# Spilled down-projection operands, a reordered output projection, and cache token sums taken by 0/1 matmuls

**Profiler page.** One profiled execution on the slowest core, in us unless ns is written; L12 is line 12 of the kernel. 1 busy time (PEld: TensorE's weight loads), 2 busy tenths in 40 slices (PEclk: granted clock), 3 DMA queues, 4 the chain that ended last, 5 costly groups with the idle time before them and its releaser, 6 DMA issues.

```text
span 1596.0 us, 28892 instructions
## 1 busy us (share of the span) xinstructions
PE 1380.2 (86%) x11068; PEld 938.7 (59%) x11068; DVE 1017.4 (64%) x1623; ACT 666.0 (42%) x1491; POOL 675.7 (42%) x598
## 2 busy tenths in 40 slices
PE   6498997887899879979794999999999999787866
PEld 3244553544444446644343888888888888566655
DVE  5799994795787546665554455555555546377863
ACT  5233324655677446662333444444444433122222
POOL 2244433785677410012533344444444414534453
PEclk9799997988999999989997999999999999899988
DMA  9666643000000267753111111111111154413352
GB/s 377 218 220 200 210 147 114 1 1 1 1 2 1 107 255 293 286 159 106 70 42 33 54 53 53 53 53 53 53 53 53 53 145 135 133 43 109 91 198 113
DMA packets 130164, 173.05 MB, mean 108 GB/s; under 512 B 4395, under 2 KB 109327, under 8 KB 127815
## 3 DMA queue, kind: packets, MB, share of 16 engines
q1 hardware_dynamic: 118495, 104.65, 20.8%
q0 software_dynamic: 11520, 67.11, 12.0%
q10 hardware_dynamic: 56, 0.01, 0.0%
HBM read 157.67 MB, written 18.50 MB: 110 GB/s over the span
## 4 chain that ended last, share of the span: by engine, by line
PE 16%; DVE 15%; issue 12%; DMA 10%; ACT 7%; POOL 3%; DVEq 1%; SPq 1%; ACTq 0%; POOLq 0%
PE psum L1959 6%; DMA arena<-in_w_up 3%; DMA arena<-in_w_gate 3%; DVE arena L2376 3%; PE psum L1927 2%; ACT arena L2135 2%; DMA arena<-in_cache_kv_sel,sel_idx 2%; DVE arena L2418 2%; DVE arena L2494 2%; PE psum L1221 2%; ACT arena L2265 2%; PE psum L1233 2%; DVE arena L2517 1%; DVE arena L2522 1%; DVE arena L2515 1%
## 5 line engine op out<-in xcount | busy, mean ns | idle before, releaser
L1959 PE MATMUL psum<-arena 128*128 128x272 f16 x5544 | 666.7, 284 | 70.3 <-DVE arena L2494 36.0
L1959 PEld LDWEIGHTS psum<-arena 128*128 128x128 f16 x5544 | 549.2, 99 | 186.5 <-DVE arena L2494 40.1
L2376 DVE SCALAR_TENSOR_TENSOR arena<-arena 128x512 f16<-128x512 f32 x154 | 138.4, 929 | 171.4 <-ACT arena L2135 171.4
L2879 PE MATMUL psum<-arena 128*128 128x512 f16 (+1 forms) x768 | 153.0, 360 | 0.0
L2646 POOL DMA_INDIRECT arena<-in_cache_kv_cmp,cmp_idx x64 | 85.4, 1334 | 140.2 <-DVE arena L2810 100.9
L1131 POOL TENSOR_TENSOR arena<-arena 128x768 f32<-128x768 f32 (+3 forms) x96 | 131.2, 1380 | 5.0
L1000 ACT ACTIVATE arena<-psum,arena 128x384 f32<-128x384 f32 (+3 forms) x192 | 104.7, 553 | 55.9 <-DVE arena L1044 25.9
L2494 DVE SCALAR_TENSOR_TENSOR arena<-arena 128x1408 f16<-128x1408 f32 x28 | 64.9, 2319 | 88.5 <-ACT arena L2265 88.5
L2879 PEld LDWEIGHTS psum<-arena 128*128 128x128 f16 x768 | 76.2, 99 | 72.6 <-issue 4.3
L1927 PE MATMUL psum<-arena 128*128 128x512 f16 (+1 forms) x432 | 101.7, 398 | 16.1 <-POOL arena L1802 15.9
L2135 ACT ACTIVATE arena<-arena 128x512 f16<-128x512 f32 x154 | 89.4, 624 | 44.5 <-DMA arena<-in_w_up 28.7
(11 more groups left out here) (310 smaller groups left out, 2011.4 us busy)
## 6 DMA issues: line engine op xcount, KB each, us to landing
arena<-in_w_down SPq DMA_DIRECT2D x40, 704.0 KB, 6.1
arena<-in_w_gate SPq DMA_DIRECT2D x22, 512.0 KB, 4.9
arena<-in_w_up SPq DMA_DIRECT2D x22, 512.0 KB, 5.0
arena<-in_x_prompt SPq DMA_DIRECT2D x16, 512.0 KB, 5.2
arena<-in_w_in SPq DMA_DIRECT2D x8, 908.0 KB, 12.0
arena<-in_cache_kv_win SPq DMA_DIRECT2D x8, 512.0 KB, 3.7
x_dram<-arena SPq DMA_DIRECT2D x8, 512.0 KB, 2.9
arena<-x_dram SPq DMA_DIRECT2D x2, 2048.0 KB, 10.8
```

The costliest lines, as they stand in the source:

```text
L1959: ins = pe.matmul(out[:, 0:TC], w[wp][:, k, :], x[xp][:, k, c * TC:(c + 1) * TC], start=(first and k == 0 and i == 0), stop=(k == n_k - 1 ...
L2376: nc.vector.scalar_tensor_tensor(slots[w][name][1], raw_q[name], WS, slots[w][name][0], ALU.mult, ALU.subtract).then_inc(w_low, 1)
L2879: ins = pe.matmul(dst[:, 0:n], hT[s][xp][:, k, :], w_in[wp][:, k, c0:c0 + n], start=(k == 0 and i == 0), stop=(k == KD - 1 and i == 2))
```

**Timings so far.**

| | us |
|---|---|
| median of 3 runs | 1600.07 (1599.2 to 1601.66) |
| the profiled execution | 1597.81 |
| its span | 1596.0 |
| PE busy | 1380.2 (86%) |
| DVE busy | 1017.4 (64%) |
| ACT busy | 666.0 (42%) |
| POOL busy | 675.7 (42%) |

**Reference program.**

```python
z = rms_norm(x) @ w_in                         # 1088 tokens, 1024 -> 1816 columns
# attention part: compressed, selected and window branch; the compressed branch of the
# samples sums the paged cache in blocks of 32 tokens:
blk  = kv.reshape(n, 32, 2, KV_HEADS, 64)      # 4096 cached tokens per sample, 128 blocks
summ = einsum('nlcgd,lcd->ncgd', blk, cmp_pos) # token weights, summed over the 32 tokens
# pooling part, then
x1 = x + rms_norm(mix @ w_out)                 # 1024 x 1024
h  = rms_norm(x1)
y  = x1 + rms_norm((silu(h @ w_gate) * (h @ w_up)) @ w_down)   # d_ff 2816
```

**Patch.** Projection: 8 raw buffers; the index list changes so that chunk c holds four whole pages, a partition one group of 4 tokens of a block (all partitions with p mod 8 equal use the same token weights, so `cmp_pos` becomes a table of 4 x 2 x 64 per partition). VectorE multiplies (1024 wide) and adds two of the four rows to the other two (512 wide). The rest of the sum is done by TensorE: 0/1 matrices `block_rows` with 32 columns, four chunks into four column groups of one PSUM range, two matmuls of 256 f32 columns per chunk. ScalarE saves the first half of a sample, VectorE adds the second (`add_sums`).

Output projection: the sample tile first, then 0, 4, 1, 5, 2, 6, 3, 7, all loops unrolled; halves of both first weight units are made between the tiles; other order on GpSimd and in the first unit.

Gate and up: per f, all seven right operands of the down projection are made; B22, T1, T3, T4 go through a one-row stage to DRAM (`spill`).

Down: no `combine`; T1, T3, T4, B22 are reloaded, each as one DMA, over operands that are used up; 7 raw buffers, 4 split buffers, weights prepared three slots ahead; `g_row2` early.

```diff
-RAW = 4
+RAW = 8
@@ gather (VectorE)
-                if c == 0:
-                    nc.vector.tensor_tensor(acc, rows, pos, ALU.mult).then_inc(prod_free, 1)
-                else:
-                    step(nc.vector.tensor_tensor(rows, rows, pos, ALU.mult))
-                    nc.vector.tensor_tensor(cmp_acc, cmp_acc, raw[k % RAW], ALU.add).then_inc(prod_free, 1)
...
+                dve.wait_ge(cmp_loaded[k // 2 % 4], 32 * (k // RAW + 1))
+                step(nc.vector.tensor_tensor(... rows, ... pos, ALU.mult))
+                nc.vector.tensor_tensor(raw[k % RAW][:, 0:2, :], raw[k % RAW][:, 0:2, :], raw[k % RAW][:, 2:4, :], ALU.add).then_inc(weighed, 1)
+            def add_sums(t):
+                dve.wait_ge(blocks_summed, 2 * t + 2)
+                dve.wait_ge(sums_saved, 2 * t + 1)
+                nc.vector.tensor_tensor(summ[:, t, :], sums_ps, summ[:, t, :], ALU.add).then_inc(sums_saved, 1)
@@ TensorE, called after project(zq) of tile t+1 with e=1 and after project(zu) of tile t with e=0
+            def sum_blocks(t, e):
+                pe.wait_ge(weighed, NCH * t + 4 * e + 4)
+                if t or e:
+                    pe.wait_ge(sums_saved, 2 * t + e)
+                if t:
+                    pe.wait_ge(kT_saved, t + 1)
+                for r in range(2):
+                    for j in range(4):
+                        ins = pe.matmul(sums_ps[32 * j:32 * (j + 1)], const("block_rows")[:, 32 * e:32 * (e + 1)],
+                                        raw[(NCH * t + 4 * e + j) % RAW][:, r, :], start=(r == 0), stop=(r == 1))
+                ins.then_inc(blocks_summed, 1)
@@ GpSimd, gathers
-                    pool.wait_ge(prod_free, k - RAW + 2)
+                if k >= RAW and k % 4 == 0:
+                    pool.wait_ge(blocks_summed, (k - RAW) // 4 + 1)
@@ ScalarE, after the copy of zkc
+                    act.wait_ge(blocks_summed, 2 * t + 1)
+                    nc.scalar.activation(summ[:, t, :], sums_ps, ACT.Copy).then_inc(sums_saved, 1)
@@ GpSimd, output projection
-            with pool.Fori(0, 2) as m:
-                slot_mix(m + 1, 1)
-                h_sums(m)
-                slot_mix(m + 2, 0)
...
+            slot_mix(3)
+            h_sums(0)
+            slot_mix(4)
+            w_sum(0)
+            h_sums(1)
+            slot_mix(5)
+            slot_mix(6)
+            h_sums(2)
+            slot_mix(7)
+            w_sum(1)
+            slot_mix(8)
+            h_sums(3)
+            h_sums(4)
@@ gate and up: VectorE, after T2
+                nc.vector.tensor_tensor(saved["11"], gated["22"], saved["11"], ALU.subtract).then_inc(a_ready, 1)
@@ ScalarE, up
                 if not last:
-                    w_highs(u + 1, 0, W_OPS[2:6])
+                    w_highs(u + 1, 0, W_OPS[2:5])
+                act.wait_ge(spilled, f * 64 + 16)
+                a_highs(f, "B22", saved["22"], a_ready, f * 6 + 2)
+                if not last:
+                    w_highs(u + 1, 0, W_OPS[5:6])
                 a_highs(f, "T1", ...)
                 if not last:
                     save_s1(u + 1, 0)
                 a_highs(f, "T2", ...)
+                a_highs(f, "T3", saved["11"], a_ready, f * 6 + 5)
                 if not last:
                     w_highs(u + 1, 0, W_OPS[6:7])
@@ ScalarE, gate
                 silu("11", c11_taken, u * 2 + 2)
+                a_highs(f - 1, "T4", saved["21"], a_low, f * 8 + (A0 - 1))
                 for c in range(2):
                     save_u(u, 0, "P5", c)
@@ GpSimd, gate (t4 = low of B21, then T4 = B21 - T2)
-                low(f - 1, "B21", saved["21"], 4)
+                t4(f - 1)
                 w_sum(2 * f + 1)
+                low(f - 1, "T4", saved["21"], 7)
@@ SP, in the loop
                 sp.wait_ge(w_low, f * 14 + 21)
                 load_gu(f + 1, 1)
+                spill_three(f)          # B22, T1, T3
+                spill(f, "T4", 8)
@@ SP, down: before the load of a raw buffer
+            reloads = {"T1": (0, 8), "T3": (1, 16), "T4": (2, 24), "B22": (3, 32)}
...
+                            sp.wait_ge(down_done, done)
+                            if n == 0:
+                                sp.wait_ge(spilled, 16 + 64 * KF)
+                            sp.dma_start(act_flat[D_RIGHT[name]].bitcast(F16), ops_dram[...]).then_inc(reloaded[n % 2], 16)
@@ down: combine_start, combine_low, combine_high, combine_end_ are gone on all engines
-        PREP_AT = {s: max(s - 2, -1) for s in range(LAST)}
+        PREP_AT = {s: s - 3 if s >= 4 else 0 if s >= 2 else -1 for s in range(28)}
```

More of the change, by code:

```diff
@@ L382, in projection_over @@
             eng.wait_ge(z_saved, TILES + 1)
[L383 to L385 removed]
+            eng.wait_ge(sums_saved, 2 * SB)
         class Paced:
@@ L1563, in program @@
         rd = Region(ffn_at)
-        d_far = [rd(dw) for _ in range(4)]
-        mid_f = [[rd(HALF), rd(HALF)], [rd(HALF), None]]
+        d_far = [rd(dw) for _ in range(2)]
+        f_scaled = [rd(D) for _ in range(3)]
+        assert d_far[1] is not None and ffn_at + 2 * dw <= stage_at and rd.at <= spare_at - 3 * dw
+        rd = Region(spare_at)
+        g_row2 = rd(D)
+        d_side = [rd(dw) for _ in range(2)]
         assert rd.at <= slots_at[0]
@@ L1613, in d_bank @@
             return (2 * s + 2) % 8 + c
[L1616 to L1633, removed]
-        PREP_AT = {s: max(s - 2, -1) for s in range(LAST)}
-        PREP_AT.update({LAST: 21, LAST + 1: 22, LAST + 2: 23, LAST + 3: 24})
+        D_RIGHT = {"B11": "B11", "B21": "B21", "T2": "T2", "T1": "B11", "T3": "B21", "T4": "T2", "B22": "B11"}
+        PREP_AT = {s: s - 3 if s >= 4 else 0 if s >= 2 else -1 for s in range(28)}
         prep_due = {}
@@ L1802, in slot_mix, with h_sums @@
                 nc.gpsimd.tensor_tensor(mix_slot[s][1][:, :, 0:n], mixT[:, :, cols], mix_slot[s][0][:, :, 0:n],
                                         ALU.subtract).then_inc(mix_ready, 1)
-            def h_sums(m):
-                x, y = (h2_f[s].rearrange("p (q k) n -> p q k n", q=2) for s in range(2))
-                if isinstance(m, int) and m == NT // 2:
+            def h_sums(g):
+                x, y = (h2_f[s].rearrange("p (q k) n -> p q k n", q=2) for s in (1, 0))
+                if g == 0:
@@ L1939, in turn @@
                 ins.then_inc(h2_turned, 1)
-            project(0, 0, first=True)
-            project(1, 1)
-            turn(0, 0)
-            with pe.Fori(0, 3) as m:
-                for s in range(2):
-                    t = m * 2 + s + 2
-                    pe.wait_ge(x1_done, t - 1)
-                    project(t, s)
-                    pe.wait_ge(h2_read, t - 1)
-                    turn(t - 1, 1 - s)
-            project(NT, 0)
-            turn(NT - 1, 1)
+            project(0)
+            for p in range(1, TILES):
+                project(p)
+                turn(p - 1)
             def product(out, w, x, n_k, c, first, done):
@@ L2305, in ffn_act @@
                         copy_out(slot - 1, c)
-                for x in combine_due[slot]:
-                    combine_high(*x)
                 for s in prep_due.get(slot, ()):
@@ L2908, in tile @@
                     project(zu, s, ATT + ZKV, PW)
+                if more:
+                    sum_blocks(t, 0)
                 pe.wait_ge(q_roped, t + 1)
@@ L2926, in _ @@
             pe.wait_ge(pt_spread, 1)
-            pe.matmul(bank(0)[:, 32:32 + SB], pt_rep, ident[0:SB, 0:SB], start=True, stop=True).then_inc(cols_turned, 1)
+            pe.matmul(bank(0)[:, 32:32 + SB], pt_rep, ident[0:SB, 0:SB], start=True, stop=True)
+            for i in range(NCH):
+                ins = pe.matmul(bank(0)[:, 40 + i * SB:40 + (i + 1) * SB], pt_rep8[:, i // 4, i % 4, :], ident[0:SB, 0:SB], start=True, stop=True)
+            ins.then_inc(cols_turned, 1)
             turn(0, 0)
```

554 lines of the change are left out of this document (274 added, 280 removed).

**Effect.** Change in run time: -4.3%.

The changed kernel takes 1530.99 us, the median of four runs (1528.94 to 1534.43), against 1600.31 for the kernel before beside it: ratio 0.9569, 95% interval 0.9549 to 0.9589. The profiled execution spans 1527.1 us, before 1596.0. The forecast was 1524, with 1500 to 1560 around it.

A forecast was written before the change was run, and what follows sets the result against it. It took VectorE and TensorE to bound the projection, a full TensorE with a slackless second chain the loop, and waits the down projection. 1597.8 - 11 - 20 + 18 - 63 = 1522, as a median 1524 us; range 1500 to 1560.

The forecast's parts named there:

- Projection, -11 forecast: Projection stage: tiles of 22.8 us for 23.69, -6 over seven tiles, and -5 from the start.
- The 0.6 for ScalarE's place in the order: Projection tile: ScalarE saves the sums before copying zu, so u transposes and the next tile come about 0.6 us later.
- The start, -5 forecast: Kernel start: `cmp_pos` shrinks from 2048 to 256 KB ahead of the last w_in load; -5 us, bounds 0 and -8.
- the sign that I named: Start of the projection: w_in's last load would come some 5 us earlier.
- Output projection, -20 forecast: Output projection: first P6 of unit 1 saved at 867 for 887.73 us; bounds -38 and -5.
- The three stalls: Output projection: waits for GpSimd's `slot_mix` of 3.9, 3.2 and 5.9 us, plus 1.7 each, 18 in all.
- Gate and up, +18 forecast: Gate and up loop: added operations lengthen the weight load, VectorE, ScalarE chain by 1.8 us a round, ten rounds.
- Down, -63 forecast: Down projection and tail: -58 us of TensorE waits without `combine`, and -5 in the tail.
- 1 (the loop costs nothing): Gate and up: the additions run beside TensorE, so the loop does not pay; 1506 us, chance 0.17.
- 2 (fed late): Down projection: reloads or GpSimd's sums hold up weights, half of 58 us is lost; 1553 us, chance 0.14.
- 3: Projection: column groups don't overlap, or drain; 3.9 us and more a tile for 1.4, +18, 1542 us, chance 0.14.
- 4 (spills on SyncE make the round): Gate and up: spills in SP's in-order queue join the loop's chain, 8 us a round; 1605 us, chance 0.05.

The follow-up runs named there:

- e_win: Changed kernel with the 4032 KB DRAM copy of the window cache issued behind the projection instead of behind the w_in loads: 1514.65 us, ratio 0.9461.
- e_idx: Changed kernel with the eight index matmuls behind the first tile's turn and VectorE's index arithmetic behind that tile's reciprocal: 1531.37 us.
- e_nospill: Changed kernel without the loop's four stores of spilled operands per f, except those of the last f: 1533.95 us, ratio 0.9583.
- e_dose: Changed kernel with the arithmetic of the 33 combine steps put back into down slots 4 to 22 on spare memory, unused: 1579.89 us, ratio 0.9872.
- e_raw5: Changed kernel with five raw buffers for w_down in place of seven: 1541.4 us, ratio 0.9616.
- e_sum2: Changed kernel with the eight matmuls of each sum_blocks call issued twice: 1542.53 us.

**Why the prediction was right, and where it was not.**

- **Projection, -11 forecast, -5.0 measured: the step that failed.** Steady tiles: the period is 23.04 us where 22.8 was forecast. Its own parts were off with opposite signs. The matmuls cost 2.14 a tile, not 1.4: the trace has two records for each of these matmuls, 16 for the eight of one call, as it has 16 for eight in the earlier trace rows. I priced one record (0.085) and multiplied by the 16 matmuls of a tile, which leave 32. By record the four groups cost 1.07 / 16 = 0.067 against 0.245 in turn. The 0.6 for ScalarE's place in the order did not come, so the period came near by luck. That leaves 0.65 a tile, and -3.1 over the stage, since the first tile took 23.06 in before and 23.57 in after.
- **The start, -5 forecast, -1.9 measured.** VectorE did finish splitting w_in 4 us sooner, the sign that I named, but TensorE then stood 19.6 us for the first gathers. Their landing set the start, not the load of w_in; e_win shows what they waited behind. Before had it as well: two waits of 8.1 and 11.9 us for VectorE, which itself waited 8.3 and 3.6 us for gathers. I had priced bytes in a queue and not asked what the next wait was for. The index matmuls do hold the first turn back 3.8 us, priced at nothing. That is worth nothing here, as the 19.6 us wait stands behind it; e_idx started the turn sooner, but not the first product.
- **Output projection, -20 forecast, -17.5 measured.** The three stalls were forecast at 13.0 and are 13.3, but one by one at 3.9, 3.2 and 5.9, and they are 6.2, 5.6 and 1.6: that the sum fits is luck. The lead-in afterwards has five more waits, 2.3, 2.7, 0.4, 1.7 and 0.6, of which I had counted 4 us.
- **Gate and up, +18 forecast, +19.3 measured.** The place, the wait at P3 for L2177, and the size, 1.94 a round for 1.8, were right, the terms of the size were not. T3's subtraction was priced at the 0.7 of an operation alone and takes 1.60 beside GpSimd; S3's low grew by 0.94, as priced; against both, S4's low had waited 1.09 for ScalarE, and that wait is gone: 1.47 in all. T4's high with the lows behind it adds 0.26 where 0.66 was forecast, and the two weight loads, from the last low to the first high, 0.22, which was in no term; e_nospill has nearly all of this too (0.16). These and -0.07 elsewhere make 1.88. An error up and one down cancel.
- **Down, -63 forecast, -64.0 measured.** e_dose shows that the work of `combine` is worth up to 49 of it, with VectorE the engine that TensorE waits for; e_raw5 shows that the two more raw buffers are worth 10 once it is gone. The fourth split buffer and the third slot of lead were not tested apart. The reloads, 2992 KB in 11.0 us, are waited for nowhere.
- **Rivals.** 1 (the loop costs nothing) is wrong by 19 us. 2 (fed late) needs five buffers to show itself, and then costs 10, not 29. 3: the groups do overlap: a record costs 0.054 us in e_sum2's difference, 4.5 times less than the 0.245 in turn. Whatever the changes of form cost is inside 0.20 us a call, 3 us in all. The Trainium skill, TensorEngine Tiling (Array Packing), "Key Properties", says that a change of mode drains TensorE; the trace does not contradict it, but the price is a quarter to a half of the 0.8 to 1.5 us a tile that I had put beside it. 4 (spills on SyncE make the round): without them, in e_nospill, the round is the same within the scatter.

**To carry to other kernels.**

When one operation of 0.7 us is added to an engine that is idle half the time, ask first whether it stands before the last step that releases a load: here two such operations cost 13 us over ten rounds, while 11 MB of stores beside the same loads cost nothing that shows. Price it at what it takes in its place, beside the engine that works then (1.60 us, not 0.73), and look what a move puts in its new place. Before a saving at the start of a kernel is counted, find what its first long wait is for; a copy that nobody needs soon, placed in front of it, cost 15 us. Work put back without its use tells the price of work from the price of order.

**What was not expected of the hardware.**

A copy of 4032 KB from DRAM to DRAM delayed gathers issued behind it by 17 us. Doubled matmuls of 32 columns by 256 in four column groups add 0.11 us each, while one in turn takes two records of 0.245. The same subtraction of 128x544 on VectorE took 1.60 us beside GpSimd's lows and 0.71 without them. The same attention code varied by 9 us from trace to trace.
